# Gate and up projection of the FFN: high and low parts of X in one matmul of 512 columns, the two halves of a bank summed on eviction

**Profiler page.** One profiled execution on the slowest core, in us unless ns is written; L12 is line 12 of the kernel. 1 busy time (PEld: TensorE's weight loads), 2 busy tenths in 40 slices (PEclk: granted clock), 3 DMA queues, 4 the chain that ended last, 5 costly groups with the idle time before them and its releaser, 6 DMA issues.

```text
span 1768.5 us, 28887 instructions
## 1 busy us (share of the span) xinstructions
PE 1675.1 (95%) x11729; PEld 1520.5 (86%) x11729; DVE 1019.9 (58%) x1324; ACT 835.7 (47%) x1169; POOL 104.9 (6%) x134
## 2 busy tenths in 40 slices
PE   6999997899999999998999998999999998989998
PEld 6999895699998999897589998886899988779997
DVE  6444554554546454578844445776655568765554
ACT  5433465443444334425744334664544456544443
POOL 0000011000000000041000000310000030110000
PEclk9999997999999999999999999999999999999999
DMA  7555451255554555433035554622455563235452
GB/s 250 205 178 186 147 187 72 90 210 180 186 190 163 178 184 188 159 128 120 1 131 189 180 180 165 167 76 92 167 190 175 197 170 125 92 124 190 170 192 90
DMA packets 41826, 276.86 MB, mean 157 GB/s; under 512 B 6785, under 2 KB 7570, under 8 KB 8850
## 3 DMA queue, kind: packets, MB, share of 16 engines
q1 hardware_dynamic: 40290, 271.00, 43.2%
q0 software_dynamic: 1456, 4.72, 1.7%
HBM read 274.65 MB, written 1.05 MB: 156 GB/s over the span
## 4 chain that ended last, share of the span: by engine, by line
PE 81%; DVE 9%; ACT 5%; issue 2%; SPq 1%; DMA 1%; POOL 1%; POOLq 0%; DVEq 0%; ACTq 0%
PE bank L694 20%; PE bank L675 14%; PE bank L677 14%; PE bank L676 14%; PE bank L655 2%; DVE w_lo L1679 2%; PE bank L606 2%; PE bank L607 2%; PE bank L608 2%; PE bank L814 1%; PE bank L816 1%; PE bank L815 1%; ACT work L1276 1%; DVE prob L1967 1%; ACT w_hi L1266 1%
## 5 line engine op out<-in xcount | busy, mean ns | idle before, releaser
L1679 DVE TENSOR_TENSOR w_lo<-raw,w_hi 128x2048 fp32r<-128x2048 f32 x255 | 583.7, 2293 | 490.6 <-ACT w_hi L1266 490.0
L1266 ACT ACTIVATE w_hi<-raw 128x2048 fp32r<-128x2048 f32 x255 | 487.1, 1917 | 500.6 <-PE bank L677 392.5
L675 PE MATMUL bank<-xt_hi,w_hi 128*128 128x256 f32 x2112 | 599.3, 284 | 7.1 <-DVE xt_lo L1711 5.7
L677 PE MATMUL bank<-xt_hi,w_lo 128*128 128x256 f32 x2112 | 597.2, 283 | 0.0
L676 PE MATMUL bank<-xt_lo,w_hi 128*128 128x256 f32 x2112 | 597.2, 283 | 0.0
L675 PEld LDWEIGHTS bank<-xt_hi,w_hi 128*128 128x128 f32 x2112 | 404.5, 192 | 11.1 <-issue 5.5
L676 PEld LDWEIGHTS bank<-xt_lo,w_hi 128*128 128x128 f32 x2112 | 404.7, 192 | 2.5
L677 PEld LDWEIGHTS bank<-xt_hi,w_lo 128*128 128x128 f32 x2112 | 404.7, 192 | 0.0
L694 PE MATMUL bank<-w_hi,h_hi 128*128 128x512 f32 x528 | 208.3, 394 | 0.2
L694 PE MATMUL bank<-w_hi,h_lo 128*128 128x512 f32 x528 | 208.5, 395 | 0.0
L694 PE MATMUL bank<-w_lo,h_hi 128*128 128x512 f32 x528 | 208.2, 394 | 0.0
(11 more groups left out here) (319 smaller groups left out, 1927.4 us busy)
## 6 DMA issues: line engine op xcount, KB each, us to landing
raw<-in_stream SPq DMA_DIRECT2D x255, 1024.0 KB, 4.9
work<-in_rpb POOLq DMA_DIRECT2D x32, 64.0 KB, 3.8
X<-in_x SPq DMA_DIRECT2D x2, 512.0 KB, 4.0
prob<-in_cmp_w POOLq DMA_DIRECT2D x1, 1024.0 KB, 5.2
O<-in_cmp_w POOLq DMA_DIRECT2D x1, 1024.0 KB, 6.9
out<-X SPq DMA_DIRECT2D x1, 1024.0 KB, 4.0
cst<-in_consts SPq DMA_DIRECT2D x1, 776.0 KB, 6.6
O<-in_final_gain POOLq DMA_DIRECT2D x1, 512.0 KB, 4.1
```

What stands on the lines that cost most here:

```text
L675: pe.matmul(o, w_hi[:, sl, cols], xt_hi[:, k, :], start=(k == 0), stop=False)
L677: ins = pe.matmul(o, w_lo[:, sl, cols], xt_hi[:, k, :], start=False, stop=(k == KD - 1))
L1266: act.activation(w_hi[:, sl, :], raw[:, sl, :], ACT.Copy).then_inc(hi_done, 1)
L1679: dve.tensor_tensor(w_lo[:, sl, :], raw[:, sl, :], w_hi[:, sl, :].bitcast(F32), ALU.subtract).then_inc(lo_done, 1)
```

**Timings so far.**

| | us |
|---|---|
| median of 3 runs | 1767.76 |
| lowest, highest | 1765.0, 1770.08 |
| the profiled execution's own time | 1770.39 |
| its span in the profile | 1768.5 |
| PE (TensorE matmul) busy | 1675.1 (95%) |
| PEld (weight load) busy | 1520.5 (86%) |
| DVE (VectorE) busy | 1019.9 (58%) |
| ACT (ScalarE) busy | 835.7 (47%) |
| mean granted TensorE clock | 0.982 |

**Task.**

```python
def swiglu(x, w_gate, w_up, w_down):
    return (jax.nn.silu(x @ w_gate) * (x @ w_up)) @ w_down

def channel_sublayer(x, n2, w_gu, cw, cb, w_dn):
    h = rms_norm_2(x, n2)
    g, u = jnp.split(h @ w_gu, 2, axis=-1)
    g = depthwise_conv_centred(g, cw, cb)
    return x + (jax.nn.gelu(g, approximate=False) * u) @ w_dn
```

**Modification.** The high and low parts of X stand side by side in one tile `xt`. A tile of `w_hi` meets both in one matmul of 512 columns, and `w_lo` meets the high part in one of 256 columns, into the first half of the bank. So a feature tile `j` of gate or up fills a bank of its own: gate and up of `j` have banks 2j and 2j+1, in every step. ScalarE copies the second halves of a pair of banks to `gu` in SBUF, VectorE adds the first halves to it, and the activation, the convolution and the product read `gu`. TensorE waits, ahead of each `j` of a gate unit but for the very first step, for VectorE's addition of the step before.

```diff
-        xt_hi = sb("xt_hi", [P, KD, S], F32R)
-        xt_lo = sb("xt_lo", [P, KD, S], F32R)
+        xt = sb("xt", [P, KD, 2 * S], F32R)
+        xt_hi, xt_lo = xt[:, :, 0:S], xt[:, :, S:2 * S]
...
+        gu = QT[:, 2560:3584].rearrange("p (j m s) -> p j m s", j=2, m=2)
... TensorE, ffn_gu
-                dst = bank[2 * (s % 2) + (0 if kind == "g" else 1)]
                 for j in range(2):
+                    if kind == "g" and (f or s):
+                        pe.wait_ge(gu_summed, on(2 * (f * STEPS + s) - 1 + j, 4, i))
+                    dst = bank[2 * j + (0 if kind == "g" else 1)]
                     for k in range(KD):
...
-                        pe.matmul(o, w_hi[:, sl, cols], xt_hi[:, k, :], start=(k == 0), stop=False)
-                        pe.matmul(o, w_hi[:, sl, cols], xt_lo[:, k, :], start=False, stop=False)
-                        ins = pe.matmul(o, w_lo[:, sl, cols], xt_hi[:, k, :], start=False, stop=(k == KD - 1))
+                        pe.matmul(dst[:, :], w_hi[:, sl, cols], xt[:, k, :], start=(k == 0), stop=False)
+                        ins = pe.matmul(dst[:, 0:S], w_lo[:, sl, cols], xt_hi[:, k, :], start=False, stop=(k == KD - 1))
+                    if kind == "u" and j == 0:
+                        ins.then_inc(up_half, 1)
... TensorE, triple
-                if s >= 2:
-                    pe.wait_ge(mul_done, on(f * STEPS + s - 1, 2, i))
... ScalarE, triple
                 if not last:
                     split(ffn_unit(f, "u", s) + NSPLIT, i)
-                act.wait_ge(unit_used, on(ffn_unit(f, "u", s) + 1, 6, i))
-                if s >= 2:
-                    act.wait_ge(mul_done, on(f * STEPS + s - 1, 2, i))
+                if f or s:
+                    act.wait_ge(mul_done, on(f * STEPS + s, 2, i))
+                for j in range(2):
+                    if j == 0:
+                        act.wait_ge(up_half, on(f * STEPS + s + 1, 2, i))
+                    else:
+                        act.wait_ge(unit_used, on(ffn_unit(f, "u", s) + 1, 6, i))
+                    act.activation(gu[:, j, :, :], bank_pair[j][:, :, S:2 * S], ACT.Copy).then_inc(gu_copied, 1)
+                act.wait_ge(gu_summed, on(2 * (f * STEPS + s) + 2, 4, i))
...
-                    act.activation(act_g[:, par, :], bank[2 * par][:, :], ACT.Silu).then_inc(actg_done, 1)
+                    act.activation(act_gp, gu[:, :, 0, :], ACT.Silu).then_inc(actg_done, 1)
... VectorE, triple
                 if not last:
                     split(ffn_unit(f, "u", s) + NSPLIT, i)
+                for j in range(2):
+                    dve.wait_ge(gu_copied, on(2 * (f * STEPS + s) + j + 1, 4, i))
+                    dve.tensor_tensor(gu[:, j, :, :], bank_pair[j][:, :, 0:S], gu[:, j, :, :], ALU.add).then_inc(gu_summed, 1)
...
-                dve.tensor_tensor(h_f, act_g[:, par, :], bank[2 * par + 1][:, :], ALU.mult).then_inc(mul_done, 1)
+                dve.tensor_tensor(h_f.rearrange("p (j s) -> p j s", j=2), act_g[:, par, :].rearrange("p (j s) -> p j s", j=2),
+                                  gu[:, :, 1, :], ALU.mult).then_inc(mul_done, 1)
```

More of the change, by code:

```diff
@@ L202, in sem @@
             return ctx.enter_context(nc.semaphore(name))
-        bank = [ctx.enter_context(nc.psum_tensor(f"bank{i}", [P, 512], F32)) for i in range(8)]
+        bank_pair = [ctx.enter_context(nc.psum_tensor(f"bank{2 * i}", [P, 2, 512], F32)) for i in range(4)]
+        bank = [bank_pair[i // 2][:, i % 2, :] for i in range(8)]
         raw = sb("raw", [P, NRAW, UNIT])
@@ L281, in build @@
         cv_mid, cv_left, cv_done = sem("cv_mid"), sem("cv_left"), sem("cv_done")
+        up_half, gu_copied, gu_summed = sem("up_half"), sem("gu_copied"), sem("gu_summed")
         pj_evac = sem("pj_evac")
@@ L673, in ffn_gu @@
                         cols = slice(k * 256 + j * P, k * 256 + (j + 1) * P)
-                        o = dst[:, j * S:(j + 1) * S]
-                        pe.matmul(o, w_hi[:, sl, cols], xt_hi[:, k, :], start=(k == 0), stop=False)
-                        pe.matmul(o, w_hi[:, sl, cols], xt_lo[:, k, :], start=False, stop=False)
-                        ins = pe.matmul(o, w_lo[:, sl, cols], xt_hi[:, k, :], start=False, stop=(k == KD - 1))
+                        pe.matmul(dst[:, :], w_hi[:, sl, cols], xt[:, k, :], start=(k == 0), stop=False)
+                        ins = pe.matmul(dst[:, 0:S], w_lo[:, sl, cols], xt_hi[:, k, :], start=False, stop=(k == KD - 1))
+                    if kind == "u" and j == 0:
+                        ins.then_inc(up_half, 1)
                 ins.then_inc(unit_used, 1)
@@ L1465, in triple @@
                     split(ffn_unit(f, "u", s) + NSPLIT, i)
-                act.wait_ge(unit_used, on(ffn_unit(f, "u", s) + 1, 6, i))
-                if s >= 2:
-                    act.wait_ge(mul_done, on(f * STEPS + s - 1, 2, i))
+                if f or s:
[7 more added lines that the diff above has]
+                act.wait_ge(gu_summed, on(2 * (f * STEPS + s) + 2, 4, i))
+                act_gp = act_g[:, par, :].rearrange("p (j s) -> p j s", j=2)
                 if f < 4:
-                    act.activation(act_g[:, par, :], bank[2 * par][:, :], ACT.Silu).then_inc(actg_done, 1)
+                    act.activation(act_gp, gu[:, :, 0, :], ACT.Silu).then_inc(actg_done, 1)
                 else:
@@ L1474, in triple @@
                     for j in range(2):
-                        act.activation(conv_y[:, par, j * S:(j + 1) * S], bank[2 * par][:, j * S:(j + 1) * S],
+                        act.activation(conv_y[:, par, j * S:(j + 1) * S], gu[:, j, 0, :],
                                        ACT.Identity, scale=tap(l, 1, s, j, i), bias=tap(l, 3, s, j, i)).then_inc(cv_mid, 1)
@@ L1895, in triple @@
                     for j in range(2):
-                        y, g = conv_y[:, par, j * S:(j + 1) * S], bank[2 * par][:, j * S:(j + 1) * S]
+                        y, g = conv_y[:, par, j * S:(j + 1) * S], gu[:, j, 0, :]
                         dve.wait_ge(cv_mid, on(2 * (l * STEPS + s) + 2, 4, i))
@@ L1906, in triple @@
                 dve.wait_ge(actg_done, on(f * STEPS + s + 1, 2, i))
-                dve.wait_ge(unit_used, on(ffn_unit(f, "u", s) + 1, 6, i))
                 if f or s:
                     dve.wait_ge(hl_done, on(f * STEPS + s, 2, i))
-                dve.tensor_tensor(h_f, act_g[:, par, :], bank[2 * par + 1][:, :], ALU.mult).then_inc(mul_done, 1)
+                dve.tensor_tensor(h_f.rearrange("p (j s) -> p j s", j=2), act_g[:, par, :].rearrange("p (j s) -> p j s", j=2),
+                                  gu[:, :, 1, :], ALU.mult).then_inc(mul_done, 1)
                 dve.wait_ge(hh_done, on(f * STEPS + s + 1, 2, i))
```

**Forecast.** The prediction took TensorE to bound the kernel where the change acts. Its terms, -15 for merged matmuls, +25 and +9 for start waits, +2.5 for convolution FFN ends, summed to +21.5, thus 1789 us, 8 in 10 between 1778 and 1800.

**Outcome.** New time over old: 1.0186, so slower.

| | before | after |
|---|---|---|
| median us | 1766.4 (4 runs) | 1801.2 (4 runs) |
| ratio, 95% interval | 1 | 1.0186 [1.0167, 1.0206] |
| the profiled execution's own time; its span | 1770.4; 1768.5 | 1801.2; 1799.4 |
| mean granted TensorE clock | 0.982 | 0.972 |

A forecast was written before the change was run, and what follows sets the result against it.

The forecast's parts named there:

- the direction: Whole kernel: slower, chance 0.88; within 0.3% 0.05; faster by over 0.3% 0.07.
- the main term: Largest cost in the sum: TensorE stands 5.0 us behind step 0 in five FFNs, 25 us.
- TensorE bounds a step, and the merged matmul saves per-matmul cost: Gate and up: TensorE never idle in a step; merging saves 7.3 ns in each of 2112 groups, 15 us.
- The wait behind step 0: Gate 1 waits for splits and first addition: 5.0 us in five FFNs, 25 us; 9 us more in the first.
- In steps 1 to 9 the down unit covers the chain: Down's 5.58 us cover splits, addition and handovers, about 5.0 us, with half a microsecond to spare.
- The ends of the two convolution FFNs: Last down unit: a copy and an addition more make it wait some 1.2 us, 2.5 us for both.
- The clock: New idle time: a falling clock, named only on the bad side, with slower additions adds up to 12 us.
- the bad side of the range: A clock falling in new idle time, or additions too slow for the slack in 54 steps: up to 12 us.
- start waits: TensorE's waits ahead of gate 1 at FFN starts: 25 us in five FFNs, 9 us more in the first.

**Why the direction and the main term were right and the size too small.**

The main cause: gate and up have one set of banks instead of two, and behind step 0 of each FFN no down unit covers the time until the banks are free. TensorE stands idle for 32.1 us in six waits, and the next unit (gate 1, the gate unit of step 1) then runs in part at half clock, which loses another 13.2 us. With the additions moved ahead of the split in step 0 alone, 41 us went and the kernel took 1760.7 us, where the kernel before took 1769.3 in the same series.

- **TensorE bounds a step, and the merged matmul saves per-matmul cost.** Right, but mis-sized. The prediction took a merged group as one down matmul of 512 columns and one of 256 at the old distances, 232.5 + 119.9 = 352.4 ns, 7.3 less than three of 256, 15 us in all. A quiet step's gate and up went from 11.51 to 11.20 us (the mean of four steps); over 32 groups that is 9.7 ns each, for 2112 groups 20.5 us. The Trainium skill, page TensorE: Matmul & The Clock Gate, section Back-to-back issue gap, gives N / 2.4 + 2.5 ns for the gap of an isolated matmul at full clock, and says itself that this leaves out the weight load of a real kernel. An estimate by that formula is a saving of 2.5 ns a group, 5 us in all. The trace does not agree with it: the distances were 232.5 ns at 512 columns and 119.9 at 256, with a weight load ahead of each, where the formula gives 215.8 and 109.2, and the measurement decides.
- **The wait behind step 0.** Right in five FFNs: 5.0 us were worked out for each, and each measured 5.1. In the first FFN 9 us more were worked out; the wait there is 6.7, and it hides one of 1.3 us for late up weights that the kernel before had, so it adds 5.4. Two things that the prediction could not read from the trace before make the difference: the splits were done and the additions could begin at 35.44 us, where in the trace before VectorE was done with them at 37.23, since the weights landed earlier in this execution, and up 0 ended later, behind the matmuls at half-clock distance at the FFN's start. In sum 34 were forecast, and about 31 were added.
- **In steps 1 to 9 the down unit covers the chain.** Right: all six waits for the additions are at gate 1, and a quiet step is shorter than before. The half microsecond of slack held in all other steps.
- **The ends of the two convolution FFNs.** Right: 2.5 us of waiting were forecast ahead of the two FFNs' last down units, 3.2 measured, 1.5 and 1.7. The copy and the addition of the second half lie between the end of the last step's up unit and the convolution.
- **The clock.** This step failed. The prediction's sum had nothing for a clock that falls in the new idle time; it named it only for the bad side of the range, with at most 12 us. The trace has 15.0 us more lost to the half clock, 13.2 of them behind the six waits. With TensorE kept busy in the same waits by useless matmuls the kernel took 1791.5 us, 10 less, and gate 1 ran at full clock in all FFNs but the first, where 4.8 us of idle time were left. With the old matmuls and a wait of 4.5 us, in the first FFN 7.7, added to the kernel before, that kernel took 1812.7 us, and gate 1 began at half clock. So the idle time itself is the cause. In the rows the granted clock is 0.50 behind each of the six waits and 1.00 in the quiet steps. The same page of the Trainium skill, section Part 1: The HAM clock gate, has two levels, 1.2 GHz after idleness and 2.4 GHz under load, and the trace agrees.

The sum by the trace: -20.5 + 31 + 3.2 + 15.0 = +28.7 us, against 30.9 between the spans. Some 1.9 of the 2.2 us that are left are the half-clock distances at the start of the first FFN, which the recorded clock doesn't show and which are no effect of the change. The same terms work for the kernel with the additions moved: -20.5, +5.0 for the one wait left, +3.3 and +3.3 for the ends and the clock make -8.9 us, against -9.5 between the spans; that bears out the saving of 20.5. The medians before and after the change are 34.8 us apart, 4 us more than the spans, since the profiled execution of the kernel before took 1770.4 us where the median is 1766.4. The forecast was +21.5: the clock was 15.0 short, which a saving 5.5 too small and start waits 3 too large offset in part. That these errors partly cancelled was luck. 1801.2 lies 1 us above the range's upper end, 1800.

**What to carry to other kernels.**

When double-buffered banks become single ones, look for the step that lacks the neighbour whose work covers the eviction, at the start of each stage above all: the steady step was free here, and one step in eleven lost more than all eleven gained. In the engines that evict, what frees a bank should stand ahead of what only prepares a later step; moving it in that one step turned 1801.2 us into 1760.7. And price an idle stretch of TensorE at its length plus the time lost to the half clock behind it, here 5.1 us plus 1.5 to 3.0.

**What the runs showed of the hardware.**

- Behind waits of 4.5 to 5.1 us the clock was at its lower level, in the changed kernel and in the old one with a wait added. The time lost to it differed in one execution from FFN to FFN, 1.5 to 3.0 us behind five waits of 5.1 us each.
- Matmuls can stand at half-clock distance at a recorded clock of 1.00: at the start of the first FFN the changed kernel's 256-column matmuls started 0.21 us ahead of the next one, as behind a wait, for some 4 us. The kernel before with the wait added had the same, the other three traces did not.
- In mixed order, one matmul of 512 columns and one of 256 took 350 ns, less than the 352.4 that the two had in streams of their own kind. A gate and up pair took 11.29, 11.10, 11.30 and 11.11 us in four steps in a row, alternating, where the kernel before had 11.51 each time; what alternates was not looked into.
